# A decoder block on eight cores: convolution quarters between the GLU products, and a few steps of the first stage in another order

### What is the reference?

```python
h = rms_norm(x, g_pre_mix)
z = h @ w_in                                   # q, k, v, glu_in, z_ga, z_gc
y_attn = dilated_attention_mixer(q, k, v, rel_bias_table, w_attn_out)   # 3 dilations, 24 heads
y_conv = conformer_conv_mixer(glu_in, ...)
merged = sigmoid(z_ga) * y_attn + sigmoid(z_gc) * y_conv
x = x + rms_norm(merged @ w_mix_out, g_post_mix)
h = rms_norm(x, g_pre_ffn)
x = x + rms_norm(swiglu_ffn(h, w_ffn_in, w_ffn_out), g_post_ffn)

def conformer_conv_mixer(glu_in, ...):
    u, gate = split(glu_in + b_glu)
    u = u * sigmoid(gate)                      # GLU, 1,024 channels
    u = causal_depthwise_conv(u, w_dw, 31 taps) + b_dw
    u = silu(layer_norm(u, g_ln, b_ln))
    return u @ w_conv_out + b_conv_out
```

### Which lines change?

It changes the order inside `own_order` (tile 16's transposes behind the product g13, some squares, scales and copies earlier or later), issues the loads of the GLU weights of groups 2 and 3 after powers 13 and 16 in place of 7 and 15, and the two tap loads after x tile 16 in place of 11. From group 3 on, the quarters of the convolution (with their copies on ScalarE and squares on VectorE) come one behind each of the products tt = 1, 2, 3 and -1; group 2 keeps its block. The fourth quarter of the block weights moves from between the squares to behind tt = 3. At the end of stage 2 the first gate's Ln and Exp on ScalarE come behind the last group instead of in the third from last.

```diff
@@ own_order
-            "PE": "t0 t1 t2 t3 g00 t4 t5 g10 t6 t7 g01 t8 t9 a11 t10 t11 b11 g02 t12 t13 a12 t14 t15 b12 g03 t16 g13 g0h g1h",
-            "ACT": "s0 s1 s2 e0 s3 e2 s4 s5 g00 e4 s6 s7 g10 e6 s8 s9 s10 s11 g01 e8 e10 s12 s13 g11 s14 s15 g02 e12 "
-                   "e14 g12 s16 g03 e16 g13 g0h g1h s17 s18 s19",
-            "DVE": "s0 s1 s2 e1 s3 e3 o s4 s5 g00 e5 s6 s7 g10 e7 s8 s9 s10 s11 g01 e9 e11 s12 s13 g11 s14 s15 g02 e13 "
-                   "e15 g12 s16 g03 g13 g0h g1h s17 s18",
+            "PE": "t0 t1 t2 t3 g00 t4 t5 g10 t6 t7 g01 t8 t9 a11 t10 t11 b11 g02 t12 t13 a12 t14 t15 b12 g03 g13 t16 g0h g1h",
+            "ACT": "s0 s1 s2 e0 s3 e2 s4 s5 g00 e4 s6 s7 g10 e6 s8 s9 s10 s11 g01 e8 e10 s12 s13 g11 s14 s15 e12 g02 s16 "
+                   "e14 g12 s17 g03 s18 g13 e16 s19 g0h g1h",
+            "DVE": "s0 s1 s2 e1 s3 e3 o s4 s5 g00 e5 s6 s7 e7 g10 s8 s9 s10 e9 s11 g01 e11 s12 s13 g11 s14 e13 s15 g02 e15 "
+                   "s16 g12 g03 s17 g13 s18 g0h g1h",
@@ pA_sync
             self.pA_load(e, n)
-            if n == 11:
+            if n == 16:
                 taps(0)
                 taps(1)
@@ pA_gpsimd
             power(n)
-            if n in (0, 1, 7, 15):
-                load_wg((0, 1, 7, 15).index(n))
+            if n in (0, 1, 13, 16):
+                load_wg((0, 1, 13, 16).index(n))
@@ pA_tensor
                 if self.halo_tile(c, tt) is not None:
                     transposes(self.halo_tile(c, tt))
-            for q in range(4):
-                conv(c - 2, q)
+                if c > 2 and tt != 0:
+                    conv(c - 2, (tt - 1) % 5)
+            if c == 2:
+                for q in range(4):
+                    conv(0, q)
@@ pA_scalar
                     evac(n)
+                if c > 2 and tt != 0:
+                    conv_evac(c - 2, (tt - 1) % 5)
             if c == 2:
                 self.pA_load(e, 23)
                 self.pA_load(e, 24)
-            for q in range(4):
-                conv_evac(c - 2, q)
+                for q in range(4):
+                    conv_evac(0, q)
@@ pA_vector
-                if 0 <= tt < 3:
+                if 0 <= tt < (3 if c == 2 else 4):
                     self.pA_weights(e, c - 1, tt)
-            for q in range(4):
-                squares(c - 2, q)
-                if q == 1:
-                    self.pA_weights(e, c - 1, 3)
+                if c > 2 and tt != 0:
+                    squares(c - 2, (tt - 1) % 5)
+            if c == 2:
+                for q in range(4):
+                    squares(0, q)
+                    if q == 1:
+                        self.pA_weights(e, 1, 3)
@@ p2_scalar
-            if G == NG - 3:
-                self.first_gate(e, 0)
...
+        self.first_gate(e, 0)
         self.first_gate(e, 1)
```

### What did one profiled run look like?

One profiled execution on the slowest core, in us unless ns is written; L12 is line 12 of the kernel. 1 busy time (PEld: TensorE's weight loads), 2 busy tenths in 40 slices (PEclk: granted clock), 3 DMA queues, 4 the chain that ended last, 5 costly groups with the idle time before them and its releaser, 6 DMA issues.

```text
span 1339.5 us, 24908 instructions; the slowest of 8 cores (1336.1 to 1339.6 us)
## 1 busy us (share of the span) xinstructions
PE 1302.3 (97%) x9116; PEld 716.5 (53%) x9116; DVE 672.5 (50%) x774; ACT 537.4 (40%) x870; POOL 367.1 (27%) x427
## 2 busy tenths in 40 slices
PE   5799999999999999999999999999999999999997
PEld 2355556776776776766444444444444444444443
DVE  5689992465665665667644447832212432221222
ACT  4555433466676676677411124621112322111111
POOL 2468851073263274150000004511101110000000
PEclk9999999999999999999999999999999999999999
DMA  9666842333244243467351206259743114444111
GB/s 244 177 168 165 182 134 67 48 86 68 45 111 84 45 100 72 82 133 197 85 85 16 32 1 179 105 95 157 126 79 63 63 48 79 76 71 75 31 48 63
DMA packets 65416, 126.86 MB, mean 95 GB/s; under 512 B 5633, under 2 KB 40465, under 8 KB 65170
## 3 DMA queue, kind: packets, MB, share of 16 engines
q0 software_dynamic: 21344, 51.91, 24.8%
q1 hardware_dynamic: 42514, 68.13, 16.0%
q10 hardware_dynamic: 1440, 5.24, 1.3%
HBM read 154.54 MB, written 22.63 MB: 132 GB/s over the span
## 4 chain that ended last, share of the span: by engine, by line
PE 91%; DMA 3%; DVE 2%; issue 2%; ACT 1%; POOL 1%; DVEq 0%; ACTq 0%; SPq 0%; POOLq 0%
PE ps L320 69%; PE ps L1791 11%; PE ps L1462 4%; PE ps L1163 3%; PE ps L1138 2%; DMA hT_halo<-w_gate 2%; DMA xin<-x_own 1%; PE ps L1780 1%; DVE xsp L791 1%; PE ps L576 1%; PE ps L1673 1%; POOL stat L500 0%; ACT junkp L682 0%; DVE wcv L775 0%; DVE uT L810 0%
## 5 line engine op out<-in xcount | busy, mean ns | idle before, releaser
L320 PE MATMUL ps<-h2T,wf 128*128 128x512 bf16 x1408 | 304.2, 379 | 0.0
L320 PEld LDWEIGHTS ps<-h2T,wf 128*128 128x128 bf16 x1408 | 137.8, 98 | 166.1
L1844 DVE TENSOR_TENSOR aT<-sgf,ps 128x512 bf16<-128x512 f32 x88 | 60.5, 687 | 237.2 <-PE ps L320 237.2
L320 PE MATMUL ps<-hT_own,wq 128*128 128x512 bf16 x768 | 175.4, 379 | 0.1
L1808 ACT ACTIVATE sgf<-ps 128x512 f32<-128x512 f32 x88 | 52.5, 597 | 245.0 <-PE ps L320 245.0
L1791 PE MATMUL ps<-wf,aT 128*128 128x512 bf16 x660 | 144.1, 379 | 0.0
L1360 DVE SCALAR_TENSOR_TENSOR tmp<-ps,bias 128x1024 f32<-128x1024 f32 x96 | 113.0, 1218 | 53.2 <-PE ps L1138 52.6
L320 PE MATMUL ps<-hT_own,wglu 128*128 128x512 bf16 (+1 forms) x640 | 122.5, 346 | 4.3 <-DVE hT_own L799 2.3
L320 PE MATMUL ps<-hT_own,hT_halo 128*128 128x512 bf16 x512 | 116.4, 379 | 1.8 <-ACT bias L1214 0.9
L320 PEld LDWEIGHTS ps<-hT_own,wq 128*128 128x128 bf16 x768 | 71.8, 98 | 81.5 <-issue 3.0
L320 PE MATMUL ps<-wq,hT_own 128*128 128x128 bf16 x1536 | 105.5, 221 | 0.0
(11 more groups left out here) (161 smaller groups left out, 1771.1 us busy)
## 6 DMA issues: line engine op xcount, KB each, us to landing
wf<-w_f POOLq DMA_DIRECT2D x55, 512.0 KB, 6.4
wq<-w_qkv POOLq DMA_DIRECT2D x12, 768.0 KB, 9.4
xin<-x_own SPq DMA_DIRECT2D x16, 512.0 KB, 8.5
x<-x_own SPq DMA_DIRECT2D x16, 512.0 KB, 17.9
y<-x SPq DMA_DIRECT2D x15, 512.0 KB, 2.6
bias<-bias SPq DMA_DIRECT2D x12, 512.0 KB, 6.0
xin<-x_halo ACTq DMA_DIRECT2D x10, 512.0 KB, 6.0
u_d<-uT SPq DMA_DIRECT2D x8, 520.0 KB, 4.7
```

The costliest lines, as they stand in the source:

```text
L320: ins = e.matmul(out, l, r, start=(start and i == 0), stop=(stop and i == len(pairs) - 1))
L1844: e.tensor_tensor(out=self.aT[:, j, qq * 512:(qq + 1) * 512], in0=self.sgf[n % 2][:, :], in1=self.bank[self.p6_pair(n) + 1][:, :], op=ALU. ...
```

### How long did it take before?

| | |
|---|---|
| timed runs | 1342.9, 1382.22, 1528.97 us (median 1382.22) |
| the profiled execution's own time | 1341.41 us |
| its span, slowest core (5) | 1339.6 us (all cores 1336.1 to 1339.6) |
| TensorE busy | 1302.3 us, 97% |
| VectorE, ScalarE, GpSimd busy | 672.5, 537.4, 367.1 us |
| chain that ended last | TensorE 91%, DMA 3%, VectorE 2%, issue 2% |
| granted TensorE clock, mean of each core | 0.996 to 0.997 |

### What happened to the run time?

New time over old: 1.0067, so slower.

| | before | after |
|---|---|---|
| median of 5 runs | 1347.12 us | 1352.45 us |
| lowest | 1342.88 us | 1351.57 us |
| profiled execution: own time | 1341.41 us | 1352.14 us |
| its spans by core | 1336.1 to 1339.6 us | 1346.1 to 1350.5 us |
| granted TensorE clock, means by core | 0.996 to 0.997 | 0.991 to 0.995 |

The ratio of after to before is 1.0067, with a 95% interval of 1.0050 to 1.0084: about 9 us slower, where 3 us less were forecast.

The account below looks back on a forecast made before the run. It took TensorE's waits for x to bound the kernel up to about 80 us, then TensorE itself, with VectorE second. 3 + 1 - 1 gave 3 us off 1341.41 us: 1338 us, range 1331 to 1345.

Parts of the forecast that it names:

- Less traffic beside x takes 3 us off the first stage.: Up to about 80 us: 1 MB of weights and the taps leave x's traffic, about 4 us of loading; 3 us off.
- An evener order brings perhaps 1 us in the groups.: From about 80 us: interleaving the convolution fills TensorE's gaps of about 3 us, VectorE nearly full; perhaps 1 us gained.
- The gate costs up to 1 us.: End of stage 2: the first gate's Ln and Exp, some 1.3 us of ScalarE, precede the last reciprocals; up to 1 us lost.
- The way to slower that the prediction named: Five groups: squares in VectorE's full queue delay GLU results, a microsecond each; late weights and gate add 3 us; about 1349 us.
- Its other 3 us: In the slower case, late weights and the gate add 3 us while x comes no earlier.

### Why was the prediction wrong?

The main cause of the 9 us is VectorE delivering results late, so that TensorE waits. In the first stage it was held by GpSimd (5.8 us: the first-stage part of the change alone took 1.0043 of the time before). In the interleaved groups it was late by its own order of work (3.8 us together with waits for the convolution's input: the interleaving alone took 1.0028).

**"Less traffic beside x takes 3 us off the first stage."** This is the step that failed most, and on both sides. The gain did not come: ScalarE's waits for x summed to 9.3 us before and 9.1 after in the mean of the cores, and TensorE's waits for scaled tiles other than tile 16 to 9.4 and 9.9. With the loads gone from beside x, x came no earlier. (Less was moved than was said, too: group 2's weights are 512 KB, and 1 MB only together with group 3's. No run moved the loads alone.)

And the new order made a loss that the forecast had no term for. It squares tile 16 earlier on ScalarE, so GpSimd reaches its four block-weight instructions at 55.07 us in place of 59.82 on core 1, and VectorE's scale of tile 16 meets them half a microsecond in. The scale took 9.86 us in place of 3.24, with the GLU result g12 queued behind it, so that TensorE waited 6.79 us at the next product, g13. That product then took 6.49 us in place of 3.62, in a stretch whose mean granted clock was 0.66. And tile 16's transposes, moved behind g13, left ScalarE's copy of them uncovered: 2.47 us. Against these two waits stand the 3.20 us ahead of tile 16's transposes, which are gone, and 4.6 us less waiting for VectorE's copies. So core 1 idled only 2.1 us more up to the first convolution quarter, while its same 404 matmuls took 5.3 us longer at a lower granted clock (2.87 of them in g13, the rest in other products): together 7.4 us. With g12 put back ahead of the scale, and nothing else, the mean core span fell by 7.9 us, to the level of the interleaving alone. With GpSimd's block weights started only behind that scale it was not held (1.27 us) and the wait at g13 was 0.5 us or less, but the time was still 1.0060 of that before, because on five cores TensorE now waited 3.1 to 8.6 us for the convolution's first input.

The rows that should have warned were read wrongly. The longest wait, 3.20 us, was taken for a late x tile, and tile 16's wait was given as 0.81 us. But the order of the products shows that the 3.20 us are tile 16's and the 0.81 those of tile 17, the first halo tile. ScalarE squared tile 16 at 57.60 us on core 1, right behind its work for g12 and without a wait for x; then the scale took 3.24 us where others take 1.28, with GpSimd's weights beside it:

```profile
57.01 0.69 ACT L699 ACTIVATE sg<-ps,vecT 128x512 f32<-128x512 f32 x1 [2.94 <-PE ps L320]
57.60 1.05 ACT L682 ACTIVATE junkp<-xin 128x1024 bf16<-128x1024 f32 x1
```

Moving loads could not shorten that.

The Trainium skill, "SBUF — State Buffer", section "Who interferes with whom", has a VectorE instruction with two SBUF inputs contend with a GpSimd instruction that reads SBUF, and one with at most one SBUF input, outside the 2-port modes, not. The traces agree: the scale (xin and gbc, both SBUF) was held, while the GLU result (PSUM and one SBUF input) kept its 1.15 us beside the same GpSimd instructions. In that section whichever of the two issues first has the shared ports for its whole instruction. Here the scale waited not for one instruction but for all four (and in another kernel for five sums), and the measurement decides.

**"An evener order brings perhaps 1 us in the groups."** Wrong in sign. It was rightly said that interleaving removes no work and that VectorE is nearly full. What was missed is the order on VectorE. Spread out, the quarters put a square ahead of the next GLU result, and TensorE waited 5.7 to 7.4 us in the groups in place of 3.0 to 3.7. As a block the quarters gave TensorE some 4.8 us of work at a group's end while VectorE did the squares; that VectorE caught up there is a reading of the order and was not tested by itself. With the interleaving kept but the squares together behind the last GLU result, the waits for those results fell to 0.5 us or less and the mean core span from 1341.1 to 1335.9 us.

**Not foreseen: the first quarter needs its input earlier.** It now runs behind the second product of a group and not behind the fifth, while its input u, the GLU's result, still has to come back from DRAM. That showed as up to 4.2 us of waiting at once in the whole change, and in the kernel with the squares together as 4.6 and 5.4 us on two of eight cores. Since the time is the slowest core's, those two kept that kernel at 1.0022 although the mean core was below before. So of the 3.8 us of the interleaving alone, the squares' place accounts for the mean core, and the trip of u for most of what the slowest core keeps. Whether the traffic of attention's weights is to blame was tried by moving their loads: the wait went, but the time rose to 1.0064 with a held scale of 6.08 us, so this is not settled. Why the trip through DRAM is longer on some cores is open.

**"The gate costs up to 1 us."** It cost nothing that shows: the lag was 10.4 us in the mean at attention's first projection and 10.2 at the end.

**The way to slower that the prediction named**, squares holding back the GLU results and about 1349 us, was the right mechanism for the interleaved groups, and was given too little weight: the range ended at 1345. That its time came out near is partly luck. Its other 3 us, for late weights and the gate, did not show, and the hold in the first stage, which it did not name, took their place.

What stays open is why VectorE waited for one GpSimd instruction before (3.24 us) and for four after (9.86). The distance between the two does not explain it: before, the scale started 0.19 us behind GpSimd's first instruction, and on three cores of the whole change it started 0.18 us behind and was held throughout. Core 0 after:

```profile
53.81 9.32 POOL L780 TENSOR_TENSOR wcv<-wtap,mask 128x1280 bf16<-128x1280 f32 x4
53.99 10.23 DVE L796 SCALAR_TENSOR_TENSOR xsp<-xin,stat,gbc 128x1024 bf16<-128x1024 f32 x1
```

One difference that the traces show is that VectorE had been idle for 1.07 us ahead of the scale before and had not after; whether that matters was not tested.

### What carries over to other kernels?

Where a row shows an instruction at two or three times its usual length, find what runs beside it on the neighbouring engine before laying its wait on a load; and do not queue an urgent result behind an instruction that can be held. When work of TensorE is spread out, keep the order on the nearly full engine behind it, so that what TensorE needs next does not queue behind what can wait. For a kernel timed by its slowest core, read all cores: two late ones undo what six have gained.

### What did the runs show of the hardware?

A VectorE instruction of two SBUF inputs (128x1024, 1.28 us alone) took 9.9 to 10.2 us beside four GpSimd instructions of 2.36 us each, 6.9 to 7.2 us when it came later in the same run of four, and 6.08 us beside five GpSimd sums of 1.16; each time it ended some 1.1 us behind the last of them. In the kernel before it took 3.24 us, and the four GpSimd instructions 10.30 in place of 9.31. GLU results (PSUM and one SBUF input) kept their 1.15 us beside the same instructions. After 6.79 us without work, TensorE's 16 matmuls took 6.49 us in place of 3.62, with mean granted clocks of 0.66 in those 20 us, which lies between full speed and its lower level of 1.2 GHz. In one profile, with equal programs on all eight cores, TensorE did not wait for the first trip of u through DRAM on one core and waited 8.6 us on another.
